# Two mixers and the first expert of a two-block transformer kernel: another order of the norm pieces, of a silu, of value copies and of one gather

## The chip, the cores and the metric

The kernel is one program on one core of a Trainium2 chip. The metric is the device time of one execution in microseconds (us), the median of the runs; the profile is one such execution. TensorE does the matmuls, VectorE and ScalarE the elementwise work and the copies out of PSUM, GpSimd a little of the same kind, and SyncE issues nearly all DMAs.

## The reference, cut to what matters

```python
def first_block(x, mem, ...):                     # x: 256 rows of 1024, DEPTH = 2
    for i in range(DEPTH):
        x = x + 0.5 * swiglu(rmsnorm(x, ffn1_norm[i]), ...)
        h = rmsnorm(x, mix_norm[i])
        if i % 2 == 0:                            # mixer 0: gated linear attention, 4 heads
            q, k, v, a_low, r, q_mem = jnp.split(h @ gla_w_in[j], GLA_SPLITS, axis=-1)
            o = gla_attention(...)
            o = rmsnorm(o, gla_out_norm[j]).reshape(...) * jax.nn.silu(r)
        else:                                     # mixer 1: latent attention, 8 heads, norms of q and k
            o = mla_attention(...)
        o_mem = memory_cross_attention(q_mem, rmsnorm(mem, mem_norm[i]), mem_w_kv[i],
                                       memq_norm[i], memk_norm[i])
        x = x + jnp.concatenate([o, o_mem], axis=-1) @ w_out[i]
        x = x + 0.5 * swiglu(rmsnorm(x, ffn2_norm[i]), ...)

def memory_cross_attention(q_mem, mem_h, w_kv, q_gain, k_gain):   # 4 heads of 128
    q = rmsnorm(q_mem..., q_gain); k = rmsnorm(k..., k_gain)
    s = einsum(q, k) * 128 ** -0.5
    return einsum(softmax(s, axis=-1), v)

def second_block(x, ...):
    ...                                           # two linear recurrences and a Fourier mix, then w_out
    h2 = rmsnorm_2(x, norm2_g)
    x = x + expert_choice_moe(h2, ...)            # router, top 32 of 256 rows for each of 16 experts
    return rmsnorm_2(x, normf_g)

def expert_choice_moe(h, ...):
    aff = jax.nn.softmax(logits, axis=-1)
    gate, idx = lax.top_k(transpose(aff), 32)
    xin = h[bidx, idx]                            # the gather
    eo = (silu(xin @ w_gate) * (xin @ w_up)) @ w_down
```

## The kernel before, in words

All of the activations stay in SBUF. Each engine has one program, written out in order, and they meet by semaphores only. The stages follow one another: feed-forward 0, mixer 0, feed-forwards 1 and 2, mixer 1, feed-forward 3, the second block's mixer, the router, and 16 experts. The feed-forwards and projections split each f32 weight tile into two parts (ScalarE copies the high part, VectorE subtracts, GpSimd does a few), and TensorE multiplies three times with 256 columns.

**Tiles of PSUM.** `plan` writes out a table: name, PSUM bank, and the engine that empties it. TensorE's `begin(name)` waits until the name that had the bank before is emptied, `end` counts up `tile_done`, and `evac` on the engine of the table waits for that count and copies. So the row order of `plan` must be that of TensorE's program, and a copy that is late holds the next tile of the same bank.

**Norm pieces.** The norm of a pair of heads is a piece: squares (`piece_squares` on ScalarE in mixer 0, `squares` on VectorE in mixer 1; two buffers, so a piece's squares wait for the matmul of the piece two before it), one matmul with ones on TensorE (`piece`, L1143, 128x512), Ln out of PSUM (`piece_log`, L1774) and Exp (`piece_root`, L1814) on ScalarE, and the product by gain and root on VectorE (`norm_pieces`, L2313), which counts up `nrm_done`. Mixer 0 has four: `n0.0`, `n0.1` for the keys of heads 0, 1 and 2, 3, `n0.2`, `n0.3` for the queries. Mixer 1 has seventeen, of which Q_A are three query pieces, Q_B the next three and K_AB the four key pieces `nh.6` to `nh.9`.

**Attention to the memory** (tag `e0` in mixer 0, `e1` in mixer 1): for each of 4 heads scores on TensorE (`head_score`, L1187), maximum on VectorE (`head_max`, L2327), Exp on ScalarE (`head_exp`, L1833), division on VectorE (`head_norm`, L2333 and L2337), transposes on TensorE (`head_turn`, L1159), their copy on ScalarE (`head_copy`, L1845), values on TensorE (`head_values`, L1169), and the copy of these into `catT` (`head_out`, on VectorE).

**Mixer 0 behind its projections.** TensorE does the four norm pieces, the state products (L1301), the scores 0 to 2, the eight output tiles `go` (L1312, L1318) with score 3 among them, the transposes and values, the transposes `gt` (L1337) and the output projection (L1213). VectorE's `gated` (L2460) multiplies the outputs by silu(r). The silu of all of r (L1930, one ScalarE instruction) stands behind the norm pieces on ScalarE; GpSimd then multiplies by the gain (L2867). `cat_part` on ScalarE and `split_cat` on VectorE split the pairs of heads in `catT` for the projection.

**Experts.** An expert is 12 weight tiles of 2 MB, each with 8 matmuls of 512 columns (L1605 for gate and up, L1631 for down), in a ring: loads 0 to 9 of the first expert fill ten buffers, load 10 waits for the first tile to be used (`moe_used` 1), load 11 for the second, load 12 for the fourth and so on, one for each tile. The first ten wait for what uses their buffers before them. The rows of an expert are gathered by matmuls with a one-hot matrix (L1566): 8 pieces k of 128 columns of x, 2 matmuls each, 128x32. In the first expert the pieces 0 to 3 and 4 to 7 go to two banks, and VectorE scales them in two halves (L2785, L2788; `xe_half`, `xe_ready`); weight tile i uses the pieces 2i and 2i + 1.

**Router.** VectorE takes 1/D-mean plus epsilon (L2717) and the negated maximum (L2718) from PSUM, GpSimd raises the first to -1/2 (L2900), VectorE multiplies the maximum by it (L2721), and ScalarE's Exp (L2099) takes both as scale and bias.

```python
            gather(0, first=True)
            expert(0, 0, None)
```

## Time and profile before

| what | us |
|---|---|
| median of 3 runs (2124.26 to 2126.77) | 2125.64 |
| the profiled execution's own time | 2124.42 |
| its span, first to last instruction | 2122.6 |
| TensorE busy in the span | 1839.8 |
| VectorE, ScalarE, GpSimd busy | 804.2, 598.8, 133.3 |
| DMA | 603.95 MB, mean 285 GB/s |

The 1.8 us between span and time lie around the program. The span has two regimes. Up to about 1200 us it is a chain of matmuls with stretches of hand-over between engines in the mixers. From there to the end the DMA engines bring the experts' weights. The busy share of TensorE is modelled and says little; the idle time in square brackets of a timeline row, and the chain of work that ended last, say more. In a timeline row "x32" counts records, and an f32 matmul leaves two.

### The profile page before, as it was taken

The numbers are of one execution on the slowest core, as the hardware profiler recorded it, in microseconds if no ns is written. First come the engines' busy times: TensorE is split into PE (matmuls) and PEld (weight loads), VectorE is DVE, ScalarE is ACT, GpSimd is POOL, SyncE is SP. The second block draws the span as 40 slices with busy tenths as digits, with TensorE's granted clock in tenths as the row PEclk, the third lists the DMA queues.
The fourth block names the chain that finished last, engine by engine and source line by source line (L and its number), as shares of the span: only waits on it lengthen the run. The fifth ranks groups of instructions, "written<-read, shape, count | busy, mean of one in ns | idle before, by whom it ended". The sixth has DMA issues, their size and how long they took to land.

```text
span 2122.6 us, 30798 instructions
## 1 busy us (share of the span) xinstructions
PE 1839.8 (87%) x13330; PEld 1360.8 (64%) x13330; DVE 804.2 (38%) x944; ACT 598.8 (28%) x702; POOL 133.3 (6%) x140
## 2 busy tenths in 40 slices
PE   8999999999999999899999987677777767667666
PEld 8999997999999997599999822222222212222221
DVE  6557557655756564766568400000000000000000
ACT  5334546443533354643347300000000000000001
POOL 4100002400000000220002000000000000000000
PEclk9999999999999999999999998897888789888888
DMA  7555552555655554065565999999999999999998
GB/s 262 186 178 179 162 179 94 165 178 178 203 172 194 194 165 133 21 208 179 178 212 170 389 428 429 427 428 428 428 428 429 428 429 429 428 428 429 428 428 349
DMA packets 182536, 603.95 MB, mean 285 GB/s; under 512 B 11952, under 2 KB 139440, under 8 KB 158016
## 3 DMA queue, kind: packets, MB, share of 16 engines
q1 hardware_dynamic: 180416, 600.90, 73.1%
q10 hardware_dynamic: 1792, 1.49, 0.2%
q8 instruction: 55, 0.90, 0.2%
q0 software_dynamic: 256, 0.52, 0.1%
q14 instruction: 17, 0.14, 0.0%
HBM read 601.84 MB, written 1.05 MB: 284 GB/s over the span
## 4 chain that ended last, share of the span: by engine, by line
PE 59%; DMA 35%; DVE 3%; ACT 2%; issue 1%; SPq 0%; ACTq 0%; POOL 0%; DVEq 0%; POOLq 0%
DMA bulk<-in_w_up 20%; PE ps L1036 20%; PE ps L1050 11%; DMA bulk<-in_w_down 8%; DMA bulk<-in_w_gate 6%; PE ps L1213 3%; PE ps L1605 3%; PE ps L1631 3%; PE ps L1107 2%; PE ps L1108 2%; PE ps L1106 2%; PE ps L1002 2%; DMA bulk<-in_ffn_w_up 2%; PE ps L1566 1%; PE ps L1230 1%; PE ps L1090 1%
## 5 line engine op out<-in xcount | busy, mean ns | idle before, releaser
L1036 PE MATMUL ps<-part,part 128*128 128x256 f32 x3840 | 460.9, 280 | 0.9 <-DVE part L2190 0.7
L1036 PEld LDWEIGHTS ps<-part,part 128*128 128x128 f32 x3840 | 456.1, 188 | 1.7 <-DVE part L2190 1.5
L1605 PE MATMUL ps<-bulk,keep 128*32 128x512 f32 x1792 | 279.1, 757 | 172.2 <-DMA bulk<-in_w_up 116.3
L1605 PEld LDWEIGHTS ps<-bulk,keep 128*32 128x32 f32 x1792 | 56.8, 127 | 387.5 <-DMA bulk<-in_w_up 154.0
L2190 DVE TENSOR_TENSOR part<-bulk,part 128x2048 fp32r<-128x2048 f32 x88 | 202.8, 2346 | 255.2 <-ACT part L1697 255.2
L1050 PE MATMUL ps<-part,part 128*128 128x256 f32 x2112 | 255.3, 279 | 0.0
L1050 PEld LDWEIGHTS ps<-part,part 128*128 128x128 f32 x2112 | 251.6, 188 | 0.0
L1697 ACT ACTIVATE part<-bulk 128x2048 fp32r<-128x2048 f32 x86 | 160.2, 1911 | 257.6 <-DMA bulk<-in_ffn_w_up 242.8
L2768 DVE TENSOR_TENSOR keep<-keep,ps 128x512 f32<-128x512 f32 x16 | 11.0, 687 | 547.8 <-PE ps L1605 547.8
L1631 PE MATMUL ps<-bulk,keep 128*32 128x512 f32 x944 | 135.8, 706 | 39.9 <-DMA bulk<-in_w_down 39.4
L2199 DVE TENSOR_TENSOR part<-bulk,part 128x2048 fp32r<-128x2048 f32 x46 | 105.3, 2306 | 45.6 <-ACT part L1712 45.6
L1631 PEld LDWEIGHTS ps<-bulk,keep 128*32 128x32 f32 x944 | 28.1, 122 | 126.7 <-DMA bulk<-in_w_down 63.9
L1712 ACT ACTIVATE part<-bulk 128x2048 fp32r<-128x2048 f32 x49 | 92.8, 1911 | 48.5 <-PE ps L1108 16.7
L2194 DVE TENSOR_TENSOR part<-bulk,part 128x2048 fp32r<-128x2048 f32 x44 | 100.7, 2290 | 4.1 <-ACT part L1702 4.1
L2110 ACT ACTIVATE keep<-ps 128x512 f32<-128x512 f32 x16 | 9.6, 597 | 317.6 <-PE ps L1605 317.6
L2112 ACT ACTIVATE keep<-ps 128x512 f32<-128x512 f32 x16 | 9.6, 597 | 315.0 <-PE ps L1610 315.0
L2779 DVE COPY keep<-ps 128x512 f32<-128x512 f32 x16 | 11.1, 692 | 218.4 <-PE ps L1631 218.4
L1106 PE MATMUL ps<-part,part 128*128 128x256 f32 x304 | 86.0, 283 | 0.0
L1107 PE MATMUL ps<-part,part 128*128 128x256 f32 x304 | 85.4, 281 | 0.0
L1702 ACT ACTIVATE part<-bulk 128x2048 fp32r<-128x2048 f32 x44 | 83.9, 1906 | 4.5 <-DMA bulk<-in_ffn_w_down 4.5
L1108 PE MATMUL ps<-part,part 128*128 128x256 f32 x304 | 85.0, 280 | 0.0
L2835 POOL TENSOR_TENSOR keep<-keep 128x512 f32<-128x512 f32 x21 | 31.2, 1485 | 759.6 <-ACT keep L1677 583.6
(306 smaller groups left out, 2205.9 us busy)
## 6 DMA issues: line engine op xcount, KB each, us to landing
bulk<-in_w_up SPq DMA_DIRECT2D x59, 2048.0 KB, 40.4
bulk<-in_w_down SPq DMA_DIRECT2D x58, 2048.0 KB, 40.4
bulk<-in_w_gate SPq DMA_DIRECT2D x53, 2048.0 KB, 40.5
bulk<-in_ffn_w_gate SPq DMA_DIRECT2D x44, 1024.0 KB, 7.5
bulk<-in_ffn_w_up SPq DMA_DIRECT2D x44, 1024.0 KB, 9.9
bulk<-in_ffn_w_down SPq DMA_DIRECT2D x44, 1024.0 KB, 5.1
keep<-in_w_gate SPq DMA_DIRECT2D x11, 2048.0 KB, 40.9
bulk<-in_w_out SPq DMA_DIRECT2D x16, 1024.0 KB, 5.0
```

The costliest lines, as they stand in the source:

```text
L1036: ins = pe.matmul(y, w_, x_, start=(k == m == 0), stop=(k == KD - 1 and m == 2))
L1050: ins = pe.matmul(yT(d), w_, h_, start=(first and d % 2 == j == m == 0), stop=(last and j == 1 and m == 2), skip_group_check=True)
L1106: pe.matmul(y, w_h, src[0][:, k, :], start=(k == 0), stop=False)
L1107: pe.matmul(y, w_h, src[1][:, k, :], start=False, stop=False)
L1108: ins = pe.matmul(y, w_l, src[0][:, k, :], start=False, stop=(k == KD - 1))
L1605: ins = pe.matmul(ps[j * CAP:(j + 1) * CAP, half, :], xe[:, k, :], w[:, kk, j * HALF:(j + 1) * HALF], start=(k == 0), stop=(k == KD - 1))
L1631: ins = pe.matmul(ps[c * CAP:(c + 1) * CAP, 2 + h, :], ehT[:, c * P + j * CAP:c * P + (j + 1) * CAP], w[:, c, h * HALF:(h + 1) * HALF], st ...
L1697: act.activation(hi(w_hi(f, b, i)), slot(3 * b + i), ACT.Copy).then_inc(gu_hi, 1)
L1712: act.activation(hi(mix_hi_part(key)), mslot(key), ACT.Copy).then_inc(mix_hi, 1)
L2190: dve.tensor_tensor(hi(slot(3 * b + i)), slot(3 * b + i), as32(w_hi(f, b, i)), ALU.subtract).then_inc(gu_split, 1)
L2194: dve.tensor_tensor(hi(slot(3 * b + 2)), slot(3 * b + 2), as32(w_hi(f, b, 2)), ALU.subtract).then_inc(dn_split, 1)
L2199: dve.tensor_tensor(hi(mslot(key)), mslot(key), as32(mix_hi_part(key)), ALU.subtract).then_inc(mix_split, 1)
```

## The change

Mixer 0:
- The table and the list of pieces take the order n0.0, n0.2, n0.1, n0.3, so that key and query pieces of heads 0 and 1 come first. TensorE waits for two norm products, does scores 0 and 1, waits for all four, and does score 2. Score 2 goes from bank 6 to bank 3, and the `go` tiles that had bank 3 go to bank 6.
- The silu of r stands right behind the copies of r on ScalarE, before the copies of the queries.
- The four `head_out` copies of `e0` go from VectorE to ScalarE, between the `head_copy`s; `head_copy` 0 goes ahead of `gla_root`.

Mixer 1, all on VectorE: the products of Q_A and the squares of Q_B[0] and Q_B[1] stand before the value copy `up_v(0)` and not behind it; the products of Q_B alternate with the squares of `nh.8` and `nh.9`; `head_norm` 2 stands before `turn_q(1)`. ScalarE's Ln of `nh.9` waits for the product whose buffer it takes.

Second block: the recurrence's first buffer is `mixT` and not `ffnbuf`, its product with gelu goes into the recurrence's own buffer; loads 0, 2 and 4 of the first expert wait for less. Router: VectorE subtracts the maximum from the logits (which needs no root), and ScalarE's Exp waits for the root and has no bias. First expert: TensorE gathers the pieces 0 to 4, does weight tile 0, gathers the pieces 5 to 7, and does tile 1.

```diff
-            pe.wait_ge(nrm_done, len(P0))
+            pe.wait_ge(nrm_done, 2)
+            for h in range(3):
+                if h == 2:
+                    pe.wait_ge(nrm_done, len(P0))
+                head_score(E_0, mem_scores, h)
             pe.wait_ge(*out_of("mv0.11"))
             pe.wait_ge(*out_of("mv0.10"))
-            for h in range(3):
-                head_score(E_0, mem_scores, h)
...
+                    if i == 1 and q is None:
+                        gather(0, range(KD // 2 + 1, KD), first=True)
...
-            gather(0, first=True)
+            gather(0, range(KD // 2 + 1), first=True)
             expert(0, 0, None)
...
+            act.wait_ge(r_done, NFFN + 2)
             for t in range(TT):
-                ins = act.activation(aff[:, t, :], tbank("ls")[:, t * (NE + 1):t * (NE + 1) + NE], ACT.Exp, scale=rcol[:, t:t + 1],
-                                     bias=small[:, 40 + t:41 + t], accum_out=small[:, 42 + t:43 + t])
+                ins = act.activation(aff[:, t, :], aff[:, t, :], ACT.Exp, scale=rcol[:, t:t + 1],
+                                     accum_out=small[:, 42 + t:43 + t])
...
-            i_ = (ffnbuf.rearrange("p (k t) -> p k t", k=KD), memhat)[dr]
+            i_ = (mixT, memhat)[dr]
...
-                if i == 0:
-                    sp.wait_ge(tile_done, done("fo3"))
-                if i == 2:
-                    sp.wait_ge(lru_in, 1)
+                if i in (0, 1):
+                    sp.wait_ge(tile_done, done(f"fo{2 * i + 1}"))
                 if i == 3:
                     sp.wait_ge(tile_done, done("fb3"))
                 if i == 4:
-                    sp.wait_ge(lru_out, 2)
+                    sp.wait_ge(lru_full, 2)
...
-            dve.wait_ge(r_done, NFFN + 2)
-            dve.tensor_tensor(small[:, 40:42], small[:, 40:42], rcol, ALU.mult).then_inc(r_max, 1)
+            dve.tensor_tensor(aff, both[:, :, 0:NE], small[:, 40:42].unsqueeze(2).broadcast_to([P, TT, NE]),
+                              ALU.add).then_inc(r_max, 1)
```

What moves stands in three pieces of the engines' order; the line numbers after are shifted by a few. **ScalarE in mixer 0, before**, from the Exps of the norm pieces (L1814) to the split of `catT` (L1722): silu (L1930) has a table load before and behind it.

```order
L1814 ACTIVATE bulk<-bulk 128x512 [waits act_out] x4
L1930 ACT_TABLE_LOAD [waits dve_out,act_out]
L1930 ACTIVATE keep<-keep 128x2048 [waits dve_out]
L1833 ACT_TABLE_LOAD
L1833 ACTIVATE keep<-ps,keep 128x256 [waits mx_done]
```

```order
L1937 ACTIVATE bulk,keep<-keep 128x256 [waits go_ssq,dve_out] x4
L1942 ACTIVATE keep<-keep 128x8 [waits go_ssq]
L1845 ACTIVATE bulk<-ps 128x512 [waits tile_done] x4
L1722 ACTIVATE part_2760<-bulk 128x512 [waits dve_out] x2
```

**And after** (L1815 the Exps, L1834 `head_exp`; L1846 `head_copy`, L1946 the root, L1775 `head_out`, L1723 the split):

```order
L1815 ACTIVATE bulk<-bulk 128x512 [waits act_out] x4
L1834 ACTIVATE keep<-ps,keep 128x256 [waits mx_done]
```

```order
L1941 ACTIVATE bulk,keep<-keep 128x256 [waits go_ssq,dve_out] x4
L1846 ACTIVATE bulk<-ps 128x512 [waits tile_done]
L1946 ACTIVATE keep<-keep 128x8 [waits go_ssq]
L1846 ACTIVATE bulk<-ps 128x512 [waits tile_done]
L1775 ACTIVATE bulk<-ps 128x256 [waits tile_done]
L1846 ACTIVATE bulk<-ps 128x512 [waits tile_done]
L1775 ACTIVATE bulk<-ps 128x256 [waits tile_done]
L1846 ACTIVATE bulk<-ps 128x512 [waits tile_done]
L1775 ACTIVATE bulk<-ps 128x256 [waits tile_done] x2
L1723 ACTIVATE part_2761<-bulk 128x512 [waits act_out] x2
```

Silu and one table load are gone from this place, and four copies have come into the last part. **VectorE in mixer 1, before**, from the last copies of `up_k(0)` to the squares of `nh.9` (L2521 squares, L2313 products, L2555 to L2559 `turn_q(0)`):

```order
L2293 COPY bulk<-ps 128x256 [waits tile_done] x2
L2293 COPY keep<-ps 128x512 [waits tile_done]
L2313 SCALAR_TENSOR_TENSOR bulk<-bulk,keep 128x512 [waits rs_done] x3
L2521 TENSOR_TENSOR bulk<-bulk 128x512 [waits tile_done,act_out,dve_out] x2
L2521 TENSOR_TENSOR bulk<-bulk 128x512 [waits tile_done,dve_out,act_out]
L2555 TENSOR_TENSOR bulk<-ps,bulk 128x512 [waits tile_done,rope_done]
L2557 TENSOR_TENSOR bulk<-bulk 128x512
L2559 TENSOR_TENSOR bulk<-bulk 128x512 [waits dve_out,dve_chain]
L2293 COPY bulk<-ps 128x256 [waits tile_done] x2
L2521 TENSOR_TENSOR bulk<-bulk 128x512 [waits tile_done,act_out,dve_out] x2
L2313 SCALAR_TENSOR_TENSOR bulk<-bulk,keep 128x512 [waits rs_done] x3
L2521 TENSOR_TENSOR bulk<-bulk 128x512 [waits tile_done,act_out,dve_out] x2
```

**And after:**

```order
L2303 COPY bulk<-ps 128x256 [waits tile_done] x2
L2323 SCALAR_TENSOR_TENSOR bulk<-bulk,keep 128x512 [waits rs_done] x3
L2527 TENSOR_TENSOR bulk<-bulk 128x512 [waits tile_done,act_out,dve_out] x2
L2303 COPY keep<-ps 128x512 [waits tile_done]
L2527 TENSOR_TENSOR bulk<-bulk 128x512 [waits tile_done,dve_out,act_out]
```

```order
L2527 TENSOR_TENSOR bulk<-bulk 128x512 [waits tile_done,act_out,dve_out] x2
L2323 SCALAR_TENSOR_TENSOR bulk<-bulk,keep 128x512 [waits rs_done]
L2527 TENSOR_TENSOR bulk<-bulk 128x512 [waits tile_done,act_out,dve_out]
L2323 SCALAR_TENSOR_TENSOR bulk<-bulk,keep 128x512 [waits rs_done]
L2527 TENSOR_TENSOR bulk<-bulk 128x512 [waits tile_done,act_out,dve_out]
L2323 SCALAR_TENSOR_TENSOR bulk<-bulk,keep 128x512 [waits rs_done]
```

The value copy has gone behind three products and two squares, and the squares of `nh.8` stand behind one product where three stood. **TensorE at the first expert, after** (L1564 the gather, L1606 the weight tiles); before, all 16 gather matmuls stood ahead of the first tile.

```order
L1564 MATMUL ps<-bulk,keep 128x32 [waits act_out,onehot_ready]
L1564 MATMUL ps<-bulk,keep 128x32 x9
L1606 MATMUL ps<-bulk,keep 32x512 [waits moe_ready0,xe_half]
L1606 MATMUL ps<-bulk,keep 32x512 x7
L1564 MATMUL ps<-bulk,keep 128x32 [waits onehot_ready]
L1564 MATMUL ps<-bulk,keep 128x32 x5
L1606 MATMUL ps<-bulk,keep 32x512 [waits moe_ready1]
```

Six of the sixteen gather matmuls now stand between tile 0 and tile 1.

## Rows read from the trace of the kernel before

**Rows 1.** The page: clock and DMA share in 40 slices, the chain by engine.
```profile
PEclk9999999999999999999999998897888789888888
DMA  7555552555655554065565999999999999999998
...
PE 59%; DMA 35%; DVE 3%; ACT 2%; issue 1%; SPq 0%; ACTq 0%; POOL 0%; DVEq 0%; POOLq 0%
```
**Rows 2.** Windows: stretch, us, busy times, then granted clock, DMA share, GB/s.
```profile
1167.00:1213.00 46.00, 44.29 (x358) 41.78 (x357) 25.74 (x50) 16.61 (x29) 1.48 (x3) 0.99 1.01 426
1213.00:1218.20 5.20, 5.20 (x27) 1.63 (x31) 0.42 (x2) 0.00 (x0) 0.00 (x0) 0.50 0.24 98
```
**Rows 3.** Timeline of the first expert and its loads: start us, us, engine, line.
```profile
1209.13 4.44 PE L1566 MATMUL ps<-bulk,keep 128*128 128x32 f32 x32
...
1211.18 0.29 DVE L2785 TENSOR_TENSOR keep<-ps,keep 128x128 f32<-128x128 f32 x1 [2.20 <-PE ps L1566]
...
1213.50 6.23 PE L1605 MATMUL ps<-bulk,keep 128*32 128x512 f32 x32
...
1217.21 2.93 SPq L834 DMA_DIRECT2D bulk<-in_w_down  x2
...
1219.56 1.89 PE L1605 MATMUL ps<-keep 128*32 128x512 f32 x16
```
**Rows 4.** Timeline of the router: the root on GpSimd, the product behind it.
```profile
1200.33 0.72 POOL L2900 TENSOR_TENSOR keep<-keep 128x2 f32<-128x2 f32 x1 [39.80 <-DVE keep L2717]
...
1201.15 0.16 DVE L2721 TENSOR_TENSOR keep<-keep 128x2 f32<-128x2 f32 x1 [0.87 <-POOL keep L2900]
```
**Rows 5.** Timeline of mixer 0, from the last query copies to the first output tile.
```profile
306.89 0.39 ACT L1774 ACTIVATE bulk<-ps 128x256 f32<-128x256 f32 x1 [5.27 <-PE ps L1108]
...
321.64 2.19 ACT L1814 ACTIVATE bulk<-bulk 128x512 f32<-128x512 f32 x4
322.39 2.74 DVE L2313 SCALAR_TENSOR_TENSOR bulk<-bulk,keep 128x512 f32<-128x512 f32 x4
323.85 1.28 ACT L1930 ACT_TABLE_LOAD   x1
325.15 1.91 ACT L1930 ACTIVATE keep<-keep 128x2048 f32<-128x2048 f32 x1
325.18 1.99 PE L1187 MATMUL ps<-bulk 128*128 128x256 f32 x8 [1.70 <-DVE bulk L2313]
...
327.87 1.13 PE L1187 MATMUL ps<-bulk 128*128 128x256 f32 x4 [0.70 <-DVE bulk L2443]
```
**Rows 6.** Timeline of mixer 0, from the head copies to the projection.
```profile
341.31 1.10 PE L1169 MATMUL ps<-bulk 128*128 128x256 f32 x4 [0.95 <-ACT bulk L1845]
...
344.68 0.62 ACT L1722 ACTIVATE part<-bulk 128x512 fp32r<-128x512 f32 x1
...
345.87 1.91 PE L1337 MATMUL ps<-keep 128*128 128x128 f32 x16
346.41 1.47 DVE L2212 TENSOR_TENSOR part<-bulk,part 128x512 fp32r<-128x512 f32 x2
...
347.54 8.64 PE L1213 MATMUL ps<-part,part 128*128 128x256 f32 x70
```
**Rows 7.** Timeline of mixer 1, around the value copy and the Q_B and K_AB pieces.
```profile
838.40 3.60 PE L1383 MATMUL ps<-bulk 128*128 128x512 f32 x8
...
840.32 0.69 DVE L2293 COPY keep<-ps 128x512 f32<-128x512 f32 x1 [2.15 <-PE ps L1383]
...
842.91 1.29 DVE L2521 TENSOR_TENSOR bulk<-bulk 128x512 f32<-128x512 f32 x2
843.74 3.17 PE L1143 MATMUL ps<-bulk,keep 128*128 128x512 f32 x6 [1.75 <-DVE bulk L2521]
...
851.93 2.07 DVE L2313 SCALAR_TENSOR_TENSOR bulk<-bulk,keep 128x512 f32<-128x512 f32 x3
...
854.75 1.96 PE L1143 MATMUL ps<-bulk,keep 128*128 128x512 f32 x4 [1.24 <-ACT bulk L1774]
```

More of the change, by code:

```diff
@@ L1558, in _, with gather @@
                 pe.wait_ge(*out_of(f"xr{i}"))
-            def gather(e, first=False):
+            def gather(e, pieces=range(KD), first=False):
                 pe.wait_ge(onehot_ready, e + 1)
-                for k in range(KD):
+                for k in pieces:
                     for t in range(TT):
@@ L1804, in piece_log @@
                 n = vals[0][0].shape[-1]
-                if i >= 4 and name not in ("nh.8", "nh.9"):
+                if i >= 4 and name != "nh.8":
                     act.wait_ge(nrm_done, i - 3)
@@ L1914, in _ @@
                         evac(f"{w}{s}{t}", dst[:, t, s * CW:(s + 1) * CW])
+            for s in range(4):
+                for t in range(TT):
+                    act.wait_ge(*out_of(f"r{s}{t}"))
+            act.activation(r_rows, r_rows, ACT.Silu).then_inc(r_silu, 1)
             for h in range(EH):
@@ L1926, in _ @@
             norm_pieces(P0, ahead=2)
-            for s in range(4):
-                for t in range(TT):
-                    act.wait_ge(*out_of(f"r{s}{t}"))
-            act.activation(r_rows, r_rows, ACT.Silu).then_inc(r_silu, 1)
             def gla_squares():
@@ L1954, in _ @@
             gla_squares()
+            head_copy(E_0, 0)
             gla_root()
-            for h in range(EH):
-                head_copy(E_0, h)
+            head_copy(E_0, 1)
+            for h in range(2):
+                head_out(E_0, h)
+                head_copy(E_0, h + 2)
+            for h in range(2, EH):
+                head_out(E_0, h)
             cat_part(0, 0, "e0.pv1")
@@ L2581, in _ @@
             up_k(0)
+            norm_pieces(Q_A)
+            squares(Q_B[0])
+            squares(Q_B[1])
             up_v(0)
-            norm_pieces(Q_A)
-            for name in Q_B:
-                squares(name)
+            squares(Q_B[2])
             turn_q(0)
@@ L2667, in recurrence @@
                     ins = dve.tensor_tensor_scan(o, a1, b1, 0.0, ALU.mult, ALU.add)
-                    if i == 0 and not dr:
-                        ins.then_inc(lru_in, 1)
                 link(ins)
```

31 lines of the change are left out of this document (15 added, 16 removed).

## The prediction

> **What bounds the kernel now.** First the page [rows 1]: the DMA share is between 5 and 7 tenths for half the span and then 9 to the end, and of the chain that ended last TensorE has 59% and DMA 35%. So there are two regimes, and the question is where one hands over to the other. The windows [rows 2] show it: from 1167 to 1213 us the DMA engines are full at 426 GB/s with the first ten weight tiles of the first expert, from 1213 to 1218.2 they are busy for 0.24 of the time, so 5.2 x 0.76 = 4.0 us are lost, and then the page has them full to the end. The timeline [rows 3] says why: the eleventh load is issued at 1217.21, when weight tile 0 has been used. That issue starts the stream that sets the end. So until tile 0 is used TensorE's chain is the bound, and what is saved anywhere ahead of that point moves the end by as much; behind it a saving is worth nothing unless a load comes late. The reader should look in each stage for TensorE's idle time in brackets and its releaser [rows 5, 6 and 7].
>
> **Mixer 0, front.** Scores 0 and 1 need two norm products. VectorE does four from 322.39 in 2.74 us, 0.69 each [rows 5]; TensorE waits 1.70 us for the fourth and starts at 325.18. With keys and queries of heads 0 and 1 first, two are done at 323.77: 1.3 us earlier, and TensorE's state products, which the 1.70 says ended at 323.5, are not later than that. Score 2 waits another 0.70 us for VectorE's state sums, because bank 6 held a state product [rows 5]. In bank 3 the tile before it is the last norm piece, read by ScalarE before 321.64. So the output tiles start 1.3 + 0.7 = 2.0 us earlier. The wait for bank 6 now falls on the second output tile, 1.2 us later than the first; VectorE has its first sum by then (maximum 0.69, sum about 0.85 behind 325.1, so 326.7 against 328.0).
>
> **Mixer 0, ScalarE.** Silu needs a table load of 1.28 and 1.91 us, together 3.2 [rows 5]. In its new place ScalarE has 5.27 us of idle time ahead of its next copy of a query tile at 306.89, so it costs nothing; without that cover all 3.2 would be TensorE's, through the bank. In the old place silu, its load and a second one stood behind 323.8 and held the first softmax Exp; this slack goes to ScalarE's squares and head copies, which have to keep up with a TensorE that is 2.0 us earlier.
>
> **Mixer 0, end.** TensorE waits 0.95 us for a head copy [rows 6]; it stays, as the copy waits for the squares ahead of it, and ScalarE's root behind it no longer delays it. Four value copies of 0.39 us [the form in rows 5] are new on ScalarE, each between two head copies; two of them stand ahead of a head copy that TensorE waits for, and I charge 0.2 us in all. So the last value product ends about 1.8 us earlier. Behind it TensorE has 1.91 us of transposes before the projection at 347.54 [rows 6]. Beside these now runs a chain that was shorter: last value copy 0.4, split on ScalarE 0.62, its low part on VectorE 0.73 (1.47 for two) and some 0.25 of waking, 2.0 us. It is as long as the transposes but begins with the third copy still queued: the projection starts 0.3 to 0.4 us behind what TensorE allows. Sum for mixer 0: **1.4 us**. From both sides: 2.0 if that chain is hidden, 0.6 if each of the four copies holds TensorE for half its length more.
>
> **Mixer 1.** At 843.74 TensorE has waited 1.75 us for the squares of Q_B[0] [rows 7], which came at 842.91, behind the value copy (840.32) and the products of Q_A. That copy had waited 2.15 us for TensorE. Products and two squares need 5 x 0.69 = 3.5 us and fit from 838.2 to 841.7, before TensorE is through with the value matmuls at 842.0 (838.40 + 3.60). So the 1.75 goes whole. What is late next: the squares of Q_B[2] wait for the first piece's matmul, which leaves a gap like the one already in the 3.17 us of six matmul records. I take 1.75. At 854.75 TensorE has waited 1.24 us for the squares of `nh.8`, which stood behind three products, 2.07 us [rows 7] (the row names ScalarE, which had been done long before). With one product ahead they come 1.38 us earlier, but those of `nh.9` follow two products and their buffer, so of the 1.24 about 0.85 remains won at the scores. Ln and Exp on ScalarE shift with the pieces. The Ln of `nh.9` waits for a product that stands two ahead of it: nothing. `head_norm` 2 ahead of `turn_q(1)` changes an order on a VectorE that is busy throughout, and the last items keep their sum: nothing. Sum: **2.6 us**; from both sides 3.1 (all of 1.75 and 1.24 and a little) and 1.2 (the second saving lost, and a third of the first, to ScalarE's logs, which TensorE's scores wait for).
>
> **Second block's mixer.** Buffers are exchanged between equal shapes. The earlier loads 0, 2 and 4 bring nothing: the tenth load still waits for the projection, and the eleventh for tile 0; cover is the 4.0 us in which the DMA engines idle [rows 2].
>
> **Router.** GpSimd's root ends at 1201.05 and VectorE's product, which ScalarE waits for, at 1201.31 [rows 4]. That hop goes; the subtraction lies beside GpSimd. **0.2 us** (0.1 to 0.3).
>
> **First expert.** The gather takes 4.44 us for 32 records, 0.139 each [rows 3]. Its scaled first half is ready at 1211.18 + 0.29 = 1211.47. With ten matmuls (20 records, 2.8 us) ahead, tile 0 starts at 1211.9 and not 1213.50: 1.6 us, and load 10 goes out at 1215.6. What is late next is load 11, which waits for tile 1, and that now has 12 gather records ahead. A load takes 2.1 MB / 426 GB/s = 4.9 us and data come 1.0 us behind the issue (1217.21 to 1218.2). So load 10 is through at 1215.6 + 1.0 + 4.9 = 1221.5, and load 11 must go out by 1220.5. The clock decides: it was full up to 1213 (0.99) and half, 0.50, up to 1218.2 [rows 2], with the gather ahead of the fall. A tile takes 3.7 us at the half clock (1213.50 to 1217.21) and 1.9 at full (1219.56). Second gather part and tile 1 take 1.7 + 1.9 = 3.6 at full and 3.3 + 3.7 = 7.0 at half; as the clock came back some 6 us after it fell, I take 5.2 with it returning in between: 1220.8, a hole of 0.3. Term: 1.6 - 0.3 = **1.3 us**.
>
> **Sum.** 1.4 + 2.6 + 0.2 + 1.3 = 5.5 us. The profiled execution took 2124.42, 1.2 under the median of 2125.64; it would become 2118.9, the median 2120.1.
>
> **Rivals.**
> (a) The clock does not fall before tile 0. The gather ahead of it is 2.8 us where it was 4.4. Tile 0 then takes 1.9 and ends at 1213.8, 3.4 us earlier than 1217.2; load 11 is no worry. Sum 1.4 + 2.6 + 0.2 + 3.4 = 7.6: 2118.0. For it: the shorter run of small matmuls. Against: they are split, not fewer. The Trainium skill, TensorE: Matmul & The Clock Gate, Part 1, has the activity monitor free-running and not restarted by a kernel, so that where the clock changes can differ between executions of one kernel; by that rule this rival and the next one would both turn up. The chances of both lean on it: 0.20 here.
> (b) The half clock holds through the second gather part and tile 1: 1215.6 + 7.0 = 1222.6, and load 11's data start at 1223.6 where load 10 ended at 1221.5. Load 12 needs tile 3, at 1226.4 with the clock back, and starts at 1228.5 against 1218.2 + 2 x 4.9 = 1228.0 now: a term of -0.5. Sum 3.7: 2121.9. If tiles 2 and 3 are slow too, it starts at 1231.0, a term of -3.0: 2124.4. For it: six more small matmuls within the low stretch. Chance 0.17.
> (c) Another wait takes the place in mixer 1: ScalarE does copies, Ln, Exp and table loads in a fixed order and its rows there leave little room, so that the scores come only 1.2 us earlier. Sum 4.1: 2121.5. With it goes that the four copies in mixer 0 cost 0.8 more: 2122.3. Chance 0.10.
> (d) Slower than before: the half clock begins ahead of the gather and lasts through tile 3. Gather part one 5.6, tile 0 3.7, part two 3.3, tile 1 3.7, tiles 2 and 3 7.4: from 1208.9 (1209.13 less the router's 0.2) to 1232.6, and load 12's data start at 1233.6, 5.6 us behind 1228.0. Against the 4.2 us of the rest that is 1.4 slower: 2127.0. It decides as soon as the stream restarts more than 4.2 us late. Against it: [rows 2] have 0.99 up to 1213. Chance 0.04.
> The forecast keeps 0.49.
>
> **Numbers.** 2120.1. Low end: 3.4 + 2.0 + 3.1 + 0.3 = 8.8, 2116.9. High end: -0.5 + 0.6 + 1.2 + 0.1 = 1.4, 2124.2. Both together are rare; I take 2117.0 to 2124.0. About 0.2%, 4.3 us, is what a measurement of this kernel can tell from no change, so faster means below 2121.4. Of the forecast's 0.49 I give 0.42 to that side, of (a) all, of (b) and (c) together 0.06: 0.68. Slower by that much needs more than (d) gives: 0.02. The rest, 0.30, is the same.
>
> **What would show it.** In mixer 0: scores starting at once behind the state products, no wait ahead of score 2, silu in the gap before the second query copy, the projection 1.4 us earlier against the state products. In mixer 1: no idle time ahead of the first Q_B piece, below 0.5 ahead of `nh.8`. At the first expert: issues of loads 10 and 11, the clock between them, and the DMA share of the stretch. Wrong if the projection of mixer 0 waits for `catT`'s split by more than 0.5 us, if ScalarE holds the scores of mixer 1, or if the DMA engines idle a second time between loads 10 and 12.

## The result, and the profile after

The kernel after has a median of 2116.08 us (2115.03 to 2118.03, 6 runs), the kernel before, in the same comparison, 2124.58 (2123.60 to 2126.77, 6 runs): ratio 0.996, 95% interval 0.995 to 0.997. That is 8.5 us shorter. The prediction had 5.5 us, and with 2120.1 (2117.0 to 2124.0) it is wrong: the time lies 0.9 us below its range. Of the 4.0 us between 2120.1 and 2116.1, 1.1 are the reference it was tied to (2125.64 against 2124.58) and 3.0 the gain.

On the page (compare [rows 1]) the change hardly shows: in the chain that ended last TensorE has gone from 59 to 58% and DMA from 35 to 38%, and slices of 53 us are too coarse for the rest. Clock and DMA share in 40 slices, and the chain by engine:

```profile
PEclk9999999999999999999999987788887878778788
DMA  7555452555655554065566999999999999999998
...
PE 58%; DMA 38%; DVE 2%; ACT 1%; issue 0%; SPq 0%; ACTq 0%; POOL 0%; DVEq 0%; POOLq 0%
```

The windows around the first expert (stretch, us, busy times, granted clock, DMA share, GB/s) answer to [rows 2]:

```profile
1206.80:1208.60 1.80, 1.79 (x17) 0.42 (x16) 0.00 (x0) 0.00 (x0) 0.00 (x0) 1.00 0.92 391
1208.60:1210.00 1.40, 1.40 (x16) 1.34 (x12) 0.00 (x0) 0.00 (x0) 0.00 (x0) 1.00 0.90 176
1210.00:1218.00 8.00, 8.00 (x78) 2.57 (x81) 0.42 (x2) 0.60 (x1) 0.00 (x0) 1.00 0.92 381
```

The clock is 1.00 throughout (2.4 GHz), where it was 0.50 from 1212.0 to 1218.8. And the timeline there (compare [rows 3]):

```profile
1204.41 2.39 PE L1564 MATMUL ps<-bulk,keep 128*128 128x32 f32 x20
1206.46 0.29 DVE L2792 TENSOR_TENSOR keep<-ps,keep 128x128 f32<-128x128 f32 x1 [2.20 <-PE ps L1564]
...
1206.81 1.92 PE L1606 MATMUL ps<-bulk,keep 128*32 128x512 f32 x16
...
1208.66 1.52 PE L1564 MATMUL ps<-bulk,keep 128*128 128x32 f32 x12
1208.79 3.64 SPq L833 DMA_DIRECT2D bulk<-in_w_down  x2
...
1210.12 1.92 PE L1606 MATMUL ps<-bulk,keep 128*32 128x512 f32 x16
```

Tile 0 starts 2.40 us behind the start of the gather and takes 1.9 us and not 3.7, and the eleventh load goes out 4.38 us behind the start of the gather, where it was 8.08.

Router (compare [rows 4]): ScalarE's Exp now follows GpSimd's root directly.

```profile
1195.92 0.72 POOL L2907 TENSOR_TENSOR keep<-keep 128x2 f32<-128x2 f32 x1 [39.80 <-DVE keep L2724]
1196.74 0.31 ACT L2109 ACTIVATE bulk<-bulk,keep 128x16 f32<-128x16 f32 x1 [3.04 <-POOL keep L2907]
```

Mixer 0 on TensorE (compare [rows 5] and [rows 6]): 0.38 us of waiting ahead of the scores where 1.70 stood, none ahead of score 2, 0.62 ahead of the first values where 0.95 stood, and a new 0.17 ahead of the projection.

```profile
325.15 2.86 PE L1183 MATMUL ps<-bulk 128*128 128x256 f32 x12 [0.38 <-DVE bulk L2323]
327.84 0.59 PE L1308 MATMUL ps<-keep,bulk 128*128 128x256 f32 x2
...
339.98 1.10 PE L1165 MATMUL ps<-bulk 128*128 128x256 f32 x4 [0.62 <-ACT bulk L1846]
...
344.54 1.91 PE L1335 MATMUL ps<-keep 128*128 128x128 f32 x16
346.62 2.63 PE L1209 MATMUL ps<-part,part 128*128 128x256 f32 x20 [0.17 <-issue]
```

Mixer 1 on TensorE (compare [rows 7]): nothing ahead of the Q_B pieces where 1.75 stood, 0.17 us ahead of the last key piece, scores at 852.50.

```profile
837.04 3.60 PE L1381 MATMUL ps<-bulk 128*128 128x512 f32 x8
840.48 3.10 PE L1139 MATMUL ps<-bulk,keep 128*128 128x512 f32 x6
...
848.23 3.17 PE L1139 MATMUL ps<-bulk,keep 128*128 128x512 f32 x6 [0.35 <-DVE bulk L2527]
851.56 1.10 PE L1139 MATMUL ps<-bulk,keep 128*128 128x512 f32 x2 [0.17 <-DVE bulk L2527]
852.50 2.75 PE L1183 MATMUL ps<-bulk 128*128 128x256 f32 x12
```

**Stage by stage.** Absolute times of two executions don't compare: mixer 0 is reached between 314.1 and 316.2 us in the traces of this study, without any edit ahead of it. So the stages are taken as differences within a trace: mixer 0 from VectorE's first masked copy to its first split of `catT`; mixer 1 from the first product of `turn_k` to the start of the last two splits, which follow one another; the router from the row maximum to the first MAX8; the first expert from the start of the gather to the issue of the eleventh load; and the rest, from that issue to the execution's end. In us:

| kernel | mixer 0 | mixer 1 | router | gather to load | rest | clock fell at the first expert |
|---|---|---|---|---|---|---|
| before | 32.03 | 67.64 | 2.95 | 8.08 | 907.2 | yes |
| after | 30.00 | 64.62 | 2.64 | 4.38 | 907.7 | no |
| after, again | 30.01 | 64.61 | 2.64 | 4.39 | 908.2 | no |
| gather in two parts only | 32.03 | 67.63 | 2.96 | 4.38 | 907.4 | no |
| whole gather | 30.00 | 64.61 | 2.63 | 8.35 | 907.4 | yes |
| mixer 1 only | 32.04 | 64.61 | 2.96 | 8.36 | 909.8 | yes |
| mixer 0 only | 30.01 | 67.63 | 2.96 | 7.28 | 907.3 | yes |
| order of pieces only | 30.32 | 67.66 | 2.96 | 7.03 | 907.3 | yes |
| values back | 29.74 | 64.61 | 2.63 | 4.38 | 907.6 | no |
| silu back | 30.56 | 64.61 | 2.63 | 4.38 | 908.2 | no |
| wide matmul in the gather | 32.87 | 67.65 | 2.95 | 6.50 | 907.5 | no |
| division of head 2 back | 30.01 | 64.96 | 2.64 | 4.38 | 907.5 | no |
| no fillers | 30.01 | 64.62 | 2.64 | 4.38 | 908.6 | no |
| values back, gather 3 + 5 | 29.41 | 64.62 | 2.64 | 3.43 | 908.7 | no |

The mixers and the router repeat within 0.03 us between kernels that have the same order there, where whole executions spread by 3 to 6 us. The one exception is mixer 0 of the kernel with the wide matmul, 32.87 where 32.03 is due. Its order is that of the kernel before, but in this execution the clock fell in the middle of the mixer, as it did in none of the other thirteen traces:

```profile
325.80:329.30 3.50, 3.50 (x9) 2.45 (x9) 2.40 (x6) 3.47 (x5) 2.05 (x4) 0.51 0.01 2
```

The gather up to the load does not repeat where the clock falls (7.03 to 8.36), and is 4.38 or 4.39 in all seven kernels that gather 5 and 3 pieces. Of the two profiled executions the account closes: mixer 0 -2.03, mixer 1 -3.02, router -0.31, gather to load -3.70, the rest +0.44, the stretch between the mixers -0.61, other -0.04, and +1.29 for an arrival at mixer 0 that was later; together -7.98, and 2116.44 - 2124.42 = -7.98. From the end of mixer 1 to the router all fourteen traces agree within 0.1 us, so the exchange of buffers in the second block shows no effect.

### The profile page after: what moved, and what is told of

Its sections match the earlier page's. It is cut to its first block, busy times and chain, and to the rows that moved or that the text cites. A ratio compares the mean times of both kernels' runs of the same rounds, so it can differ in the third digit from the quotient of the medians.

```text
span 2114.6 us, 30799 instructions
## 1 busy us (share of the span) xinstructions
PE 1848.2 (87%) x13330; PEld 1367.2 (65%) x13330; DVE 802.9 (38%) x940; ACT 598.9 (28%) x705; POOL 133.2 (6%) x140
## 4 chain that ended last, share of the span: by engine, by line
PE 58%; DMA 38%; DVE 2%; ACT 1%; issue 0%; SPq 0%; ACTq 0%; POOL 0%; DVEq 0%; POOLq 0%
DMA bulk<-in_w_up 21%; PE ps L1032 21%; PE ps L1046 11%; DMA bulk<-in_w_down 8%; DMA bulk<-in_w_gate 8%; PE ps L1209 3%; PE ps L1606 3%; PE ps L1632 2%; PE ps L1103 2%; PE ps L1104 2%; PE ps L1102 2%; PE ps L998 2%; PE ps L1112 1%; DMA bulk<-in_ffn_w_up 1%; PE ps L1114 1%; PE ps L1113 1%
## 5 line engine op out<-in xcount | busy, mean ns | idle before, releaser
L1606 PE MATMUL ps<-bulk,keep 128*32 128x512 f32 x1792 | 274.0, 744 | 165.3 <-DMA bulk<-in_w_up 113.0
L1606 PEld LDWEIGHTS ps<-bulk,keep 128*32 128x32 f32 x1792 | 56.6, 124 | 376.2 <-DMA bulk<-in_w_up 153.4
L1564 PEld LDWEIGHTS ps<-bulk,keep 128*128 128x128 f32 x512 | 78.4, 244 | 3.3 <-issue 3.2
```

Of the source, the lines that this page charges most:

```text
L1606: ins = pe.matmul(ps[j * CAP:(j + 1) * CAP, half, :], xe[:, k, :], w[:, kk, j * HALF:(j + 1) * HALF], start=(k == 0), stop=(k == KD - 1))
```

## The experiments

**One part alone, or taken away.** Theory S: the split of the gather itself keeps TensorE at full clock. Theory P: the clock falls at a moment of the execution, and the kernel after missed it since TensorE came 4.7 us earlier.

The gather in two parts, in the kernel before:

```diff
-            gather(0, first=True)
+            gather(0, range(KD // 2 + 1), first=True)
...
+                    if i == 1 and q is None:
+                        gather(0, range(KD // 2 + 1, KD), first=True)
```

> The kernel before with the gather of the first expert in two parts and nothing else. TensorE comes to the gather at the same moment as before (1209.1 us), so the low clock (0.50 from about 1212.0 on) has the same place in time to fall in. Theory S, the split itself keeps TensorE at full clock because matmuls with 512 columns come 1.6 us sooner: no low clock around the first expert, weight tile 0 takes 1.9 us and ends at about 1213.4 where it ended at 1217.2, and the kernel is 3.4 to 3.8 us shorter. Theory P, the low clock belongs to a moment of the execution and the changed kernel missed it since it came 4.7 us earlier: the clock falls at about 1212 again, tile 0 begins at 1211.9 and ends near 1215.6, and the kernel is 1.3 to 1.6 us shorter.

Measured: clock 1.00 at the first expert, 4.38 us from gather to load, so S and not P. Windows of this kernel:

```profile
1200.00:1211.00 11.00, 9.28 (x81) 8.30 (x78) 5.38 (x21) 4.62 (x9) 0.88 (x2) 1.00 1.01 427
1211.00:1218.00 7.00, 6.99 (x64) 4.51 (x68) 0.71 (x3) 0.00 (x0) 0.61 (x2) 1.00 0.93 358
```

The time doesn't follow in full: median 2124.23 (11 runs) against 2126.02 (32), ratio 0.9994 (0.9985 to 1.0003), 1.8 us by the medians, where the stage won 3.7 and the expectation of S had 3.4 to 3.8. The interval ends at 3.2 us, and 1.8 is nearer to the 1.3 to 1.6 that P had. So S is right in what the clock does and not in what the kernel gets from it. In the profiled execution, 1.7 us shorter than that of before, the 3.7 are there, but TensorE came to the gather 1.8 us later (1210.92 and 1209.13), by stretches that the edit doesn't touch. Six of the runs lie at 2122.1 to 2124.2, five at 2125.1 to 2126.2. What the slower five did wasn't recorded.

The kernel after with the whole gather (the same lines taken back):

> The changed kernel with the whole gather ahead of weight tile 0 again. Theory S: the clock falls some 3 us behind the start of the gather as it did before (granted 0.50 at tile 0, which takes 3.7 us), and what is left is mixers and router: 2.2 + 3.0 + 0.3 less some 0.8 of unrelated shifts, 4.7 to 5.5 us shorter than before, 3.4 to 3.8 longer than the changed kernel. Theory P: TensorE comes 4.7 us earlier and keeps the full clock at tile 0 (1.9 us), which ends at about 1210.7: 6.5 to 7.3 us shorter than before.

Measured: 2119.73 (10 runs), ratio 0.9973 (0.9964 to 0.9983). TensorE came 5.8 us earlier in this trace than before (1203.38 and 1209.13), and the clock fell all the same, 2.5 us behind the start of the gather. Windows:

```profile
1200.00:1203.30 3.30, 2.97 (x26) 2.69 (x24) 1.65 (x7) 1.07 (x1) 0.00 (x0) 1.00 1.01 432
1203.30:1206.00 2.70, 2.70 (x26) 2.65 (x24) 0.29 (x1) 0.00 (x0) 0.76 (x2) 0.98 1.03 443
1206.00:1212.40 6.40, 6.40 (x34) 3.06 (x38) 0.42 (x2) 0.00 (x0) 0.00 (x0) 0.50 0.25 102
```

P is out: the fall goes with the gather, not with the moment. In time this kernel and the kernel after were never run on one chip. Against the kernel before, each on its chip, they have 0.9973 and 0.9961 (the change again, below), 2.6 us apart by the ratios, where the stage differs by 4.0. So a part of what the stage wins is missing here as well.

Mixer 1 alone (VectorE's order and ScalarE's wait), and mixer 0 alone (the three edits there):

```diff
+            norm_pieces(Q_A)
+            squares(Q_B[0])
+            squares(Q_B[1])
             up_v(0)
-            norm_pieces(Q_A)
-            for name in Q_B:
-                squares(name)
+            squares(Q_B[2])
...
```

> The kernel before with only mixer 1's order on VectorE (and ScalarE's wait for the buffer of nh.9). The prediction had 2.6 us for it. The trace after shows the output projection of mixer 1 3.0 us earlier against the stage's beginning. If the saving passes through to the end and the clock falls at the first expert as before: 2.6 to 3.1 us shorter. If a shift of 3 us alone is enough to keep the clock up at tile 0 (theory P): 4.5 to 5 us shorter.

> The kernel before with only the three edits of mixer 0 (order of the norm pieces, silu in ScalarE's wait, value copies on ScalarE). The prediction had 1.4 us (0.6 to 2.0); the trace after shows the output projection of mixer 0 2.2 us earlier against the stage's beginning. If that passes through: 2.2 us shorter, with 1.4 if the three value copies cost what the prediction said and the 2.2 is a matter of that one execution. With the clock kept up at tile 0 besides (theory P): 4 us.

Measured: mixer 1 alone 2123.38 (11 runs), ratio 0.9987 (0.9978 to 0.9996), the stage 3.03 us shorter; mixer 0 alone 2123.46 (11 runs), ratio 0.9988 (0.9979 to 0.9997), the stage 2.02 shorter. Both medians are 2.6 us below their before, and in both the clock fell at the first expert. So the two mixers pass through to the end, as the prediction's first part says. The profiled execution of mixer 1 alone is only 0.9 us shorter than that of before, though it issues the eleventh load 3.4 us earlier: the rest took 909.8. Its window over the last gate and up tiles, and then that of before, 3.4 us later:

```profile
2086.00:2098.50 12.50, 9.85 (x34) 3.29 (x27) 1.11 (x2) 0.60 (x1) 0.00 (x0) 0.50 1.00 423
```

```profile
2089.40:2101.90 12.50, 8.71 (x48) 2.77 (x44) 1.11 (x2) 0.60 (x1) 0.00 (x0) 0.86 1.00 427
```

With the clock at 0.50 through the last gate and up tiles TensorE came late to the four down tiles, and the end hung on TensorE (window of the same kernel, DMA share 0.27 while TensorE is busy throughout):

```profile
2107.00:2110.00 3.00, 3.00 (x22) 0.58 (x14) 0.00 (x0) 0.00 (x0) 0.00 (x0) 1.00 0.27 103
```

This took back 2.5 us of the gain in this execution. The chain that ended last leaves the DMAs with the last up tile in this trace, and also in those of before and of silu back; in the other eleven it leaves them with a down tile. So an end on TensorE doesn't cost by itself (before has the shortest rest, 907.2); with the low clock just ahead of it, in this one trace, it did. That this is what spreads the runs of the first experiment is argued, not shown.

**What holds the clock.** One matmul more, of 512 columns, in the middle of the whole gather of the kernel before:

```diff
                     if first and k == KD // 2 - 1:
                         ins.then_inc(gx_half, 1)
+                        pe.matmul(bank(0), ident, xn[:, 0, 0:HALF], start=True, stop=True)
```

> The kernel before with the whole gather ahead of tile 0 and one matmul more of 512 columns (0.86 us at full clock, its result is used by nothing) in the middle of the gather. Four traces with a whole gather have the clock falling to 0.50 between 2.4 and 3.2 us behind its start; two with the gather in two parts have no fall there. If what TensorE streams decides (wide columns sooner), the clock stays up: issue of the eleventh load 3.9 + 0.9 + 1.9 = 6.7 us behind the start of the gather, where it was 8.1 to 8.4, 1.4 us shorter than before. If not, the gather is 0.9 to 1.7 us longer and nothing else changes: 0.9 to 1.7 us slower than before.

Measured: the clock stayed at 1.00, and the eleventh load went out 6.50 us behind the start of the gather, 1.6 us sooner than before although TensorE had 0.9 us more to do. Timeline (the added matmul is L1571) and window:

```profile
1209.65 1.94 PE L1566 MATMUL ps<-bulk,keep 128*128 128x32 f32 x16
1211.43 1.10 PE L1571 MATMUL ps<-keep 128*128 128x512 f32 x2
1212.37 1.87 PE L1566 MATMUL ps<-bulk,keep 128*128 128x32 f32 x16
1214.17 3.64 PE L1606 MATMUL ps<-bulk,keep 128*32 128x512 f32 x32
```

```profile
1210.00:1217.00 7.00, 7.00 (x61) 4.59 (x64) 0.71 (x3) 0.00 (x0) 0.34 (x1) 1.00 0.67 283
```

In time, 2124.80 (11 runs), ratio 0.9997 (0.9988 to 1.0006), no change that can be told: the interval holds both the 1.4 us expected and no change at all. All five traces with 32 narrow records in a row have the fall; the nine where wide matmuls come earlier don't. This kernel gives one of the nine traces. The case rests on all of them together, since elsewhere the clock also falls in some executions and not in others. The windows of the kernel after and of that before in a stretch of 256-column matmuls ahead of all the edits, the same program in both, with a granted clock of 0.50 and of 1.00:

```profile
256.60:260.00 3.40, 3.40 (x18) 3.40 (x17) 0.00 (x0) 3.31 (x5) 0.00 (x0) 0.50 0.00 0
```

```profile
256.60:260.00 3.40, 3.40 (x32) 3.40 (x31) 0.00 (x0) 3.31 (x5) 0.00 (x0) 1.00 0.02 5
```

Seven of the fourteen traces have this fall near 256 us, and it doesn't go with any edit.

**Mixer 0 taken apart.** The value copies back on VectorE (with the first head copy behind ScalarE's root again), silu back in its old place, and the order of the pieces alone in the kernel before:

```diff
-            head_copy(E_0, 0)
             gla_root()
-            head_copy(E_0, 1)
-            for h in range(2):
-                head_out(E_0, h)
-                head_copy(E_0, h + 2)
-            for h in range(2, EH):
-                head_out(E_0, h)
+            for h in range(EH):
+                head_copy(E_0, h)
...
```

> The changed kernel with the four value copies of mixer 0 back on VectorE, between its products of the output norm. The prediction charged these copies 0.2 us directly and 0.3 to 0.4 us at the projection (together 0.6 of the 2.0 that the front of the mixer brings), so by the prediction mixer 0, from its first masked copy on VectorE to the split of catT, gets 0.5 us shorter than the 30.0 us of the changed kernel. The trace after shows no wait of TensorE for a value copy and 0.17 us ahead of the projection: by it the copies cost 0.2 at most, and taking them back brings nothing, or costs the 0.3 us by which the wait ahead of the first values went from 0.95 to 0.62.

> The changed kernel with silu(r) back behind the norm pieces on ScalarE. Then a table load of 1.28 us, silu of 1.91 and another load of 1.28 stand between the norm pieces' Exps, which end at 325.1 in the trace after, and the first softmax Exp, which ran at 327.05: it would begin at about 329.6, 2.5 us later. If ScalarE has that much slack, nothing: TensorE's output tiles do not need it. If it has not, TensorE waits at the transposes or at the first values, which hang on ScalarE's squares and head copies; there the wait of 0.62 us would grow by up to 2.5, and mixer 0 be 2 us longer than 30.0. The prediction's words (the slack goes to ScalarE's squares and head copies) are for the second; the sum of the stage would then be nothing won but the order of TensorE's waits.

> The kernel before with the order of the norm pieces and the bank of score 2 in mixer 0 and nothing else. The two other edits of the mixer are worth 0.56 us (silu) and -0.26 (value copies with the root's place) when taken out of the changed kernel, so the order alone should bring 2.03 - 0.56 + 0.26 = 1.7 us: mixer 0 30.3 us and not 32.0. If silu's place is what makes room for the order (ScalarE late for the first values), less: 30.6 to 31.0.

Measured: values back 29.74 and 2117.54 (5 runs, 0.9962, 0.9949 to 0.9976), silu back 30.56 and 2117.66 (5 runs, 0.9961, 0.9947 to 0.9974), order alone 30.32, one run of 2121.94. So the order brings 1.7 us of the 2.0, silu's place 0.56, and the value copies with the root's place take 0.26 away. The order alone came out as the other two runs said (30.3). Where silu's 0.56 shows (TensorE's first values, 1.19 us of waiting with silu back, 0.62 in the kernel after):

```profile
339.97 1.10 PE L1165 MATMUL ps<-bulk 128*128 128x256 f32 x4 [1.19 <-ACT bulk L1846]
```

Of the two parts of the third edit, the head copy ahead of the root saves 0.33 (0.95 against 0.62 ahead of the first values; 29.74 against 29.41 in the last kernel below), and the copies on ScalarE cost 0.59 at the split (30.00 against 29.41), of which 0.41 reach TensorE's projection.

**Mixer 1, the term at nothing.** The division of head 2 behind `turn_q(1)` again:

```diff
+            turn_q(1)
             head_norm(E_1, 2)
-            turn_q(1)
```

> The changed kernel with the division of head 2 in mixer 1 behind turn_q(1) on VectorE again. The prediction gave this exchange nothing. The traces have 0.33 us less from the first scores to the first of the M_1 scores than before, which no other edit accounts for: mixer 1, 64.6 us from the first product of turn_k to the last split, should then take 64.9 to 65.0. If the prediction's nothing is right, 64.6.

Measured: 64.96, one run of 2117.88. The exchange is worth 0.34 us, in a stage that eight other traces have at 64.61 or 64.62.

**The change again, on one chip with the others:**

> The changed kernel unaltered, beside the others on one chip. By the stages of the traces it should be 9.1 us shorter in all (mixer 0 2.0 to 2.2, mixer 1 3.0, router 0.3, first expert 3.7), by the first comparison 8.5. From the issue of the eleventh load to the end five traces have 907.3 to 907.7 us and one 909.8, where TensorE had the low clock in the last expert: if that is what spreads the times, this trace has one of the two as well.

Measured: 2117.99 (5 runs) against 2125.17 (15), ratio 0.9961 (0.9947 to 0.9974). The stages repeat to 0.02 us; the rest is 908.2, between the two values.

**Can the end be mended, and can more be had?** The fillers in the last expert taken out, and a kernel with the two better halves (value copies on VectorE, first head copy ahead of the root; 3 pieces ahead of tile 0 and 5 behind it, two of them scaled first):

```diff
-                    if third and i < 11:
-                        for _ in range(2 if i == 8 else 1):
-                            pe.matmul(bank(0), ident, xn[:, 0, 0:HALF], start=True, stop=True)
```

> The changed kernel without the four matmuls of 512 columns whose result nothing uses, between the down tiles of the last expert of each round of three. From the issue of the eleventh load to the end nine traces have 907.2 to 908.2 us and one 909.8, and in that one TensorE reached the last down tiles late, at the low clock, with the four fillers (4.2 us with what they hold up) on its path. If the end hangs on TensorE in many executions, the median gets 0.5 to 2 us shorter; if the fillers are what keeps the clock up there, the last tiles take 3.7 us each and the kernel is 2 us or more longer; if the DMA stream sets the end in nearly all, no change.

```diff
-            gather(0, range(KD // 2 + 1), first=True)
+            gather(0, range(3), first=True)
...
-                        gather(0, range(KD // 2 + 1, KD), first=True)
-                    if i == 2 and q is None:
+                        gather(0, range(3, KD), first=True)
                         pe.wait_ge(xe_ready, 1)
```

Since only the pieces 0 and 1 are scaled first, tile 1 now waits for the scaling of the rest (`xe_ready`), which before only tile 2 did.

> The changed kernel with two things other. Mixer 0: value copies back on VectorE, but the first head copy still ahead of ScalarE's root; by the stages of two earlier traces the first brings 0.26 and 0.33 more on top, so mixer 0 takes 29.4 us and not 30.0. First expert: TensorE gathers 3 of 8 pieces ahead of tile 0, VectorE scales two of them first, 5 pieces stand between tile 0 and tile 1. Tile 0 begins 1.4 us behind the start of the gather and not 2.4, the eleventh load goes out 3.4 us behind it and not 4.4; but the DMA engines idle for only 0.9 us there in the trace after, so 0.9 is what can be won if the clock stays up. In all 1.5 us less than the changed kernel. Rival: the clock falls again since five pieces of narrow matmuls stand together behind tile 0; then tile 1 is late and the second wait for a load, none so far, eats the 0.9.

Measured: without fillers 2117.09 (5 runs, 0.996, 0.9947 to 0.9974), no change that can be told; the rest is 908.6 in its trace, so nothing was gained there either. The other kernel: mixer 0 29.41 and the load 3.43 us behind the gather, both as worked out, and no more: 2117.14 (5 runs, 0.996, 0.9946 to 0.9973), against 2117.99 for the kernel after in the comparison above. In the profiled execution the rest is 908.7, 1.0 more than in the kernel after; but the kernel without fillers has 908.6 with its load at 4.38, so the rest alone proves nothing. Windows of this kernel:

```profile
1200.00:1206.90 6.90, 6.57 (x56) 4.76 (x55) 1.72 (x7) 0.90 (x1) 0.76 (x2) 1.00 1.02 437
1206.90:1209.40 2.50, 2.05 (x23) 1.94 (x22) 0.44 (x2) 0.00 (x0) 0.00 (x0) 1.00 0.81 243
1209.40:1213.40 4.00, 4.00 (x40) 1.30 (x44) 0.05 (x1) 0.00 (x0) 0.00 (x0) 1.00 1.02 422
1213.40:1215.00 1.60, 1.60 (x24) 0.41 (x15) 0.00 (x0) 0.20 (x1) 0.00 (x0) 1.00 0.92 256
```

The stream has two dips here. Against its full 427 GB/s they lose 2.5 x (1 - 243/427) = 1.1 us and 1.6 x (1 - 256/427) = 0.6 us. The one dip of the kernel after loses 1.0 x (1 - 33/427) = 0.9 us and 2.0 x (1 - 229/427) = 0.9 us (its windows stand at the end of this document). So 1.7 against 1.8: what the earlier eleventh load brings is lost again behind it. TensorE waited for the scaled pieces ahead of tile 1, and the thirteenth load (a row of this kernel, then one of the kernel after) went out later against the start of the gather:

```profile
1209.38 1.92 PE L1605 MATMUL ps<-bulk,keep 128*32 128x512 f32 x16 [0.45 <-DVE keep L2791]
...
1214.95 0.35 SPq L833 DMA_DIRECT2D keep<-in_w_gate  x1
```

```profile
1215.69 0.35 SPq L833 DMA_DIRECT2D keep<-in_w_gate  x1
```

That is 11.74 us behind the gather's start at 1203.21, and 11.28 behind the start at 1204.41. This is the second wait that the expectation named as its rival, without a fall of the clock. No version here beats the kernel after by more than can be told.

## Why the prediction was wrong, point by point

- **The bound** (TensorE's chain up to tile 0, then the stream) holds in the traces: whatever a stage won showed in the issue of the eleventh load, and from there the rest is 907.2 to 908.7 us in all traces but one. That one has 909.8 and shows a second place where TensorE's chain counts, the last expert. In the times it holds for the mixers (2.6 us each by the medians, where the stages won 2.0 and 3.0) and only in part for the first expert (1.8 us, where the stage won 3.7).
- **Mixer 0**, 1.4 predicted, 2.0 to 2.2 measured, at or just above the upper of its bounds, 0.6 and 2.0. TensorE's projection came 2.21 earlier against the stage's start (346.62 - 315.67 = 30.95, and 347.54 - 314.38 = 33.16 before). The front brought 2.3 and not 2.0: from the first score to the first output tile there were 3.66 us (325.18 to 328.84) and now are 2.69 (325.15 to 327.84), 0.97 less for a wait of 0.70, since matmuls that follow one another without a wait also overlap (2.86 us for the twelve records, where 1.99 and 1.13 stood). The wait for the first head copy did not stay: 0.33 less, as the copy passed the root. The 0.2 charged for copies between head copies doesn't show as a wait of its own. The 0.3 to 0.4 at the projection was right: 0.41 (2.62 ahead at the transposes, 2.21 at the projection).
- **Silu.** That it costs nothing in its new place is right: load and silu stand at 303.01 and 304.30 in the trace after. That its room goes to ScalarE's squares and head copies is right too, and is worth 0.56.
- **Mixer 1**, 2.6 predicted, 3.02 measured, so rival (c) is out. The two big waits came as worked out: from the value matmuls to the Q_B pieces 1.90 less (1.75), from there to the scores 0.79 less (0.85). The miss is the step "changes an order on a VectorE that is busy throughout", with its "nothing", which measured 0.34: the order of the divisions counts even if their sum stays. TensorE waits there for a division (0.76 us ahead of a transpose in the trace after), though how the 0.34 come about was not followed further.
- **Router**, 0.2 (0.1 to 0.3) predicted, 0.31 to 0.32 measured: the two Exps are shorter as well (0.31 and 0.29 where 0.36 and 0.35 stood), now without the per-row bias and out of SBUF instead of PSUM; which of the two does it was not tried.
- **First expert**, 1.3 predicted, 3.7 measured. This is the part that failed, and the step is "and load 10 goes out at 1215.6": tile 0 was given 3.7 us at the half clock. The clock did not fall at all, and tile 0 took 1.9, which is 1.8 of the 2.4 us missed. "I take 5.2 with it returning in between" added a hole of 0.3 that did not open. The last 0.3 to 0.4 lie in the gather: its first 20 records take 2.4 us and not 2.8, as 0.139 a record was an average over both clocks. [rows 2] hide that, for 0.99 over 46 us already holds the first microsecond at the half clock, from 1212.0 on, when TensorE was still in the gather.
- **Why the clock stayed up.** The forecast took the fall of [rows 2] as given and let tile 0 have it; it was a result of the gather standing whole. The size of both parts can be estimated from the kernel with the wide matmul: 6.50 less the 0.86 of that matmul is 5.64, a whole gather at full clock, so the order of work is worth 5.64 - 4.38 = 1.3 us, and the clock 8.08 - 5.64 = 2.4 in the profiled execution of before (1.4 to 2.7 in the five traces). This is rival (a), to which the prediction gave 0.20 and a term of 3.4, for the right reason ("the shorter run of small matmuls"), and then discounted it with "they are split, not fewer". Rival (b) and (d) needed a low clock and fall with it. How much of the 3.7 reaches the kernel's time is less sure, 1.8 us by the medians of the first experiment.
- The prediction leaned on the Trainium skill there (TensorE: Matmul & The Clock Gate, Part 1: the activity monitor is free-running, so where the clock changes can vary between executions). The traces agree in part: with a whole gather the fall came between 2.5 and 4.0 us behind its start, and near 256 us it came in seven traces of fourteen. But at the first expert whether it fell went with the program's order in all fourteen.
- **The earlier loads** at nothing: the stream was not short of them in any trace, and this edit wasn't tried alone.
- **The sum.** Right for both mixers in sign and place, with three small terms low by 0.7, 0.4 and 0.1, and one large term low by 2.4. With these the stages add up to 9.1 us, and the times give 8.5 and, in the second comparison, 7.2; where the rest stays is open. The low end of the range stood 8.6 us under its reference of 2125.64; the difference measured, 8.5, would lie just inside, but the kernel before came out at 2124.58 in the larger comparison, and a range in absolute time has to hold that too. All its upper bounds were needed at once: mixer 0 at 2.0, mixer 1 at 3.0 of 3.1, the expert above its 3.4.

## What to carry to other kernels

Where a low granted clock stands next to the step that is moved, ask what the engine streamed just ahead of it and whether the edit changes that. An average over a long window can hide where the fall begins. Two executions of a kernel don't tell if the fall is chance: here it took fourteen traces, nine without the fall and five with it, and an edit that only inserts one wide matmul. Compare stages within one trace, from a mark to a mark that is the same in each: here the mixers repeat within 0.03 us as long as the clock stays up, so an edit of 0.3 us can be seen in a single trace of a 2,100 us kernel whose times spread by 3 to 6 us. Look at the granted clock of the stage first (it made 0.84 us of difference once), and don't take a stage's gain for the kernel's: the first expert won 3.7 us and the median 1.8. And when a chain hands over to a stream, count the bytes that the stream moves less, behind the first load too, and not only its idle time.

## What the runs showed of the hardware

- With 32 narrow records (128x32) in a row ahead of tile 0 TensorE's clock fell from 2.4 to 1.2 GHz in five traces of five, while the engine counted as busy throughout; with at most twenty before wide matmuls came, or one 512-column matmul behind sixteen, it stayed at 2.4 GHz in nine of nine. The clock also fell where no edit had been made, near 256 us in seven traces of fourteen and in mixer 0 in one.
- A load that starts with no other in flight moved about half the bytes in its first 2 us (229 and 238 GB/s, where 427 follow) although the engines count as busy. The windows of the kernel after, behind 1.0 us of idle, and then that of the kernel before:

```profile
1208.50:1209.50 1.00, 1.00 (x12) 0.84 (x8) 0.00 (x0) 0.00 (x0) 0.00 (x0) 1.00 0.11 33
1209.50:1211.50 2.00, 2.00 (x23) 1.06 (x26) 0.42 (x2) 0.00 (x0) 0.00 (x0) 1.00 0.98 229
1211.50:1225.00 13.50, 12.22 (x114) 3.94 (x110) 1.11 (x2) 1.19 (x2) 0.60 (x2) 1.00 1.00 427
```

```profile
1218.00:1220.00 2.00, 2.00 (x18) 0.44 (x14) 0.00 (x0) 0.00 (x0) 0.00 (x0) 0.80 0.92 238
```

  So a drained stream costs, by this estimate, 2 x (1 - 229/427) = 0.9 us more than its idle time, and the prediction's 1.0 us from issue to data is not all of the restart. A busy share alone hides this; the GB/s beside it shows it.
